# Other byte offsets for the operands that TensorE streams, in a two-block fp32 model

## The edit

The order of the buffers stays. The unused room between them changes in size: 192 bytes in place of 64 behind `high`, 320 behind `ln_last`, 64 behind `ap`, 320 behind `xp`. Counted from the start of `ring`, the buffers from `h` to `par2` and from `xc` on move from 64 to 192 bytes past a multiple of 512, and those from `pt` to `xp` from 320 to 192. `ring` itself starts 128 bytes past a multiple of 512, by the change's own words, so the moving operands lie 320 bytes past one after the change (before: 192 or 448), and the weights 128 past before and after. In the feed-forwards the three slots of `hid`, `hidlo` and `hidhi` were side by side; now the third starts 320 bytes later, which puts it 128 bytes past a multiple of 512.

```diff
-    half_line = lambda k: sb(f"half_line{k}", 16)
-    half_line(0)
+    def room(name, n):
+
+        sb(name, n)
+    room("past_high", 48)
     h, hparts = typed_twice("h", ND * S)
...
     m.ln_last = sb("ln_last", 16)
-    half_line(1)
+    room("past_ln_last", 80)
     pt, ptr = typed_twice("pt", 4096)
     ap_ = sb("ap", ND * (S + TAPS_A - 1))
-    half_line(2)
+    room("past_ap", 16)
     ac, acr = typed_twice("ac", ND * S)
     xp, xp_parts = typed_twice("xp", NXB * (S + TAPS_B - 1))
-    half_line(3)
+    room("past_xp", 80)
     xc, xc_parts = typed_twice("xc", NXB * S)
...
     m.silu = tiles(pt[:, 0:768], 3)
-    m.hid, m.hidlo = tiles(pt[:, 768:1536], 3), tiles(ptr[:, 768:1536], 3)
-    m.hidhi = tiles(ptr[:, 1536:2304], 3)
+    slots = lambda a, places: [a[:, at:at + S] for at in places]
+    HID, HIDHI = (768, 1024, 1360), (1664, 1920, 2256)
+    m.hid, m.hidlo, m.hidhi = slots(pt, HID), slots(ptr, HID), slots(ptr, HIDHI)
...
                 for n in range(ND):
-                    x = product3(mm, ps[:, n // 2, (n % 2) * S:(n % 2 + 1) * S], m, i, n, m.hidhi[:, f % 3],
-                                 m.hidlo[:, f % 3], start=False, stop=last, skip_group_check=True)
+                    x = product3(mm, ps[:, n // 2, (n % 2) * S:(n % 2 + 1) * S], m, i, n, m.hidhi[f % 3],
+                                 m.hidlo[f % 3], start=False, stop=last, skip_group_check=True)
...
-                act(m.hidhi[:, f % 3], m.hid[:, f % 3], ACT.Copy).then_inc(sem["hidhi"], 1)
+                act(m.hidhi[f % 3], m.hid[f % 3], ACT.Copy).then_inc(sem["hidhi"], 1)
...
-                tt(m.hid[:, f % 3], ps[:, b, S:2 * S], m.silu[:, f % 3], ALU.mult).then_inc(sem["hid"], 1)
+                tt(m.hid[f % 3], ps[:, b, S:2 * S], m.silu[:, f % 3], ALU.mult).then_inc(sem["hid"], 1)
...
-                tt(m.hidlo[:, f % 3], m.hid[:, f % 3], m.hidhi[:, f % 3], ALU.subtract)\
+                tt(m.hidlo[f % 3], m.hid[f % 3], m.hidhi[f % 3], ALU.subtract)\
                     .then_inc(sem["hidlo"], 1)
```

More of the change, by code:

```diff
@@ L2860, in hidden @@
             v.wait_ge(sem["relu"], at("relu", fk + 1))
-            tt(m.hid[:, f % 3], m.silu[:, f % 3], m.silu[:, f % 3], ALU.mult).then_inc(sem["hid"], 1)
+            tt(m.hid[f % 3], m.silu[:, f % 3], m.silu[:, f % 3], ALU.mult).then_inc(sem["hid"], 1)
         def hidden_low(f, fk):
             v.wait_ge(sem["hidhi"], at("hidhi", fk + 1))
-            tt(m.hidlo[:, f % 3], m.hid[:, f % 3], m.hidhi[:, f % 3], ALU.subtract)\
+            tt(m.hidlo[f % 3], m.hid[f % 3], m.hidhi[f % 3], ALU.subtract)\
                 .then_inc(sem["hidlo"], 1)
```

## What the kernel has to compute

```python
def swiglu_ffn(u, w_gate, w_up, w_down):
    return (jax.nn.silu(u @ w_gate) * (u @ w_up)) @ w_down

# first block, for each of 2 layers
        u = modulate(h, mod[:, 0, 0], mod[:, 0, 1])
        y = swiglu_ffn(u, ffn_w_gate[l, 0], ffn_w_up[l, 0], ffn_w_down[l, 0])
        h = layer_norm(DN_ALPHA * h + MACARON_WEIGHT * mod[:, 0, 2] * y, ln_g[l, 0], ln_b[l, 0])
...
# second block, for each of 2 layers
    x = x + mixed @ w_out
    u = jax.nn.relu(rmsnorm(x, norm_ffn) @ w_ff1)
    return x + (u * u) @ w_ff2
```

## The kernel as it stood

| | |
|---|---|
| median of 3 runs | 2650.83 us (2647.97 to 2651.24) |
| the profiled execution's own time | 2644.98 us |
| its span | 2642.9 us |
| PE busy | 2535.6 us (96%) |
| DVE busy | 1854.6 us (70%) |
| ACT busy | 1249.0 us (47%) |
| POOL busy | 1000.1 us (38%) |
| granted TensorE clock, mean | 0.989 of full speed |
| chain that ended last | PE 82%, DVE 9%, ACT 3%, POOL 3% |

### One profiled run, no edit

How to read it: one execution, slowest core, us unless ns; L and a number is a source line. 1 busy time by engine, 2 the same in 40 slices (tenths; PEclk the granted TensorE clock), 3 DMA queues, 4 the chain that set the end, 5 groups by cost and what they waited for, 6 DMA issues and landing times.

```text
span 2642.9 us, 51832 instructions
## 1 busy us (share of the span) xinstructions
PE 2535.6 (96%) x19834; PEld 2395.2 (91%) x19834; DVE 1854.6 (70%) x2870; ACT 1249.0 (47%) x2067; POOL 1000.1 (38%) x588
## 2 busy tenths in 40 slices
PE   3999999999999999999999999999998999998999
PEld 3999999888889989989998878999988999988999
DVE  6775899566685686669985766775856676766676
ACT  2444456245554454444542555444554444554444
POOL 2433987200033233369860000333640344640344
PEclk9999999899999999999999999999999999999999
DMA  8775874333477678767642325775433556534564
GB/s 332 254 270 178 275 229 143 104 99 109 138 268 241 181 244 272 239 221 234 197 135 87 99 97 204 261 243 152 152 112 121 158 184 187 151 118 124 156 186 132
DMA packets 131493, 481.31 MB, mean 182 GB/s; under 512 B 14848, under 2 KB 14848, under 8 KB 130560
## 3 DMA queue, kind: packets, MB, share of 16 engines
q1 hardware_dynamic: 107280, 389.12, 46.8%
q0 software_dynamic: 23040, 83.90, 8.8%
q10 hardware_dynamic: 1008, 6.00, 0.6%
HBM read 475.82 MB, written 3.15 MB: 181 GB/s over the span
## 4 chain that ended last, share of the span: by engine, by line
PE 82%; DVE 9%; ACT 3%; POOL 3%; DVEq 2%; issue 1%; DMA 0%; SPq 0%; ACTq 0%; POOLq 0%
PE ps L457 21%; PE ps L459 20%; PE ps L458 20%; PE ps L709 4%; PE ps L563 2%; DVE ps L1659 2%; POOL eb L2034 1%; POOL ring_parts L1982 1%; PE ps L511 1%; PE ps L939 1%; PE ps L468 1%; DVE eb L1400 1%; PE ps L471 1%; PE ps L469 1%; DVE ring_parts L1452 1%
## 5 line engine op out<-in xcount | busy, mean ns | idle before, releaser
L458 PE MATMUL ps<-u_parts,high 128*128 128x256 f32 x3808 | 1064.7, 280 | 0.0
L458 PEld LDWEIGHTS ps<-u_parts,high 128*128 128x128 f32 x3808 | 717.2, 188 | 0.4
L1073 ACT ACTIVATE high<-ring 128x1024 fp32r<-128x1024 f32 x461 | 485.6, 1056 | 387.9 <-PE ps L459 352.7
L457 PE MATMUL ps<-ac_parts,high 128*128 128x256 f32 x1952 | 546.8, 280 | 10.5 <-DVE ring_parts L1452 7.0
L459 PE MATMUL ps<-ac_parts,ring_parts 128*128 128x256 f32 x1952 | 544.7, 279 | 0.0
L1987 POOL TENSOR_TENSOR ring_parts<-ring,high 128x1024 fp32r<-128x1024 f32 x88 | 225.9, 2567 | 466.1 <-ACT high L1073 466.1
L457 PE MATMUL ps<-h_parts,high 128*128 128x256 f32 x1328 | 378.7, 285 | 7.0 <-POOL ring_parts L1982 5.5
L457 PEld LDWEIGHTS ps<-ac_parts,high 128*128 128x128 f32 x1952 | 366.5, 188 | 13.1 <-DVE ring_parts L1452 9.1
L459 PE MATMUL ps<-h_parts,ring_parts 128*128 128x256 f32 x1328 | 372.2, 280 | 0.0
L1982 POOL TENSOR_TENSOR ring_parts<-ring,high 128x1024 fp32r<-128x1024 f32 x138 | 332.0, 2416 | 94.1 <-ACT high L1073 92.8
L459 PEld LDWEIGHTS ps<-ac_parts,ring_parts 128*128 128x128 f32 x1952 | 366.1, 188 | 0.0
(11 more groups left out here) (475 smaller groups left out, 5044.1 us busy)
## 6 DMA issues: line engine op xcount, KB each, us to landing
ring<-stream_dram SPq DMA_DIRECT2D x736, 512.0 KB, 3.6
xc<-ada_dram POOLq DMA_DIRECT2D x84, 512.0 KB, 5.7
z<-ada_dram POOLq DMA_DIRECT2D x36, 512.0 KB, 6.7
qr<-ada_dram POOLq DMA_DIRECT2D x36, 512.0 KB, 6.1
h_aside<-ac ACTq DMA_DIRECT2D x2, 1024.0 KB, 4.0
eb<-ada_dram POOLq DMA_DIRECT2D x4, 512.0 KB, 5.1
h<-h_aside ACTq DMA_DIRECT2D x2, 1024.0 KB, 6.2
conb<-con_dram ACTq DMA_DIRECT2D x1, 1032.0 KB, 7.7
```

Source lines behind the costliest of these rows:

```text
L457: mm(out, hi, xh, start=start, stop=False, **kw)
L458: mm(out, hi, xl, start=False, stop=False, **kw)
L1073: act(high_of(m, i), chunk_of(m, i), ACT.Copy).then_inc(made, 1)
```

## Expected

It took TensorE's back-to-back 128x256 products to bound the kernel. 2650.8 us, no gain from the new place, plus 1 us for the third slot gave about 2652 us, 8 times in 10 between 2618 and 2666.

## Timing with the edit

| | before | after |
|---|---|---|
| median | 2651.03 us (2647.97 to 2651.91, 4 runs) | 2614.52 us (2610.04 to 2616.67, 4 runs) |
| span of the profiled execution | 2642.9 us | 2610.5 us |
| PE busy | 2535.6 us | 2496.9 us |
| DVE busy | 1854.6 us | 1854.8 us |
| ACT busy | 1249.0 us | 1249.9 us |

A forecast was written before the change was run, and what follows sets the result against it.

The forecast's parts named there:

- What bounds the kernel: Feed-forwards and mixers' projections: TensorE starts 128x256 products without idle time at 2.4 GHz; chain of waits 82% on PE.
- The failed step: Moving tiles at 320 past a multiple of 512: likeliest 117.8 ns per product, as at 192 and 448, so no gain.
- two stretches: Kernel before: 24 pt_parts products (448 past) at 117.9 ns each; 27 cmp_parts and u_parts products (192 past) at 117.8 ns.
- The third slot, taken as a cost of 0 to 6 us: Third slot of hid, hidlo, hidhi: some 1216 products, 0 to 5 ns more each; 1 us taken.
- The other side: Some 16,000 products: new place eases a clash of moving and stationary reads by 2 ns, near 2619 us; faster 0.33.
- The groups in which it saw most of these products: Profile groups of 3 x 1216 products, cited for the third slot and for most of the some 16,000 products.

## Review

### Why the prediction was wrong

The prediction was no change (2652 us), and the kernel became 1.4% faster (2614.5 us). The cause is the spacing of TensorE's products: 12849 of 16412 followed one another at 113.3 ns after the change, and 1552 before, when most stood at 117.8 ns. That is worth 50 us, of which some 18 us came back as longer gaps, dearer third slots and other work on PE, some of it at 1.2 GHz.

- **What bounds the kernel: right.** TensorE does, 96% busy before and after, and only its busy time moved (2535.6 to 2496.9 us); VectorE's, ScalarE's and GpSimd's stayed within 2.3 us.
- **The failed step: that a moving tile 320 bytes past a multiple of 512 would cost what one 192 or 448 past costs, 117.8 ns.** It was read from two stretches that both ran at 117.8 ns, and taken as what a place costs. But the same trace had 24 products in 2.72 us, 113.3 ns each, at 300 us, with the moving tiles at 192. A product's spacing isn't fixed by its place. A stream of products takes a level when it starts behind a wait and nearly always keeps it: in the kernel before, none of 127 unbroken streams changed its level; in the kernel after, one did without a third slot, behind a gap of 122 ns. The place sets how often the fast level comes up. With all moving tiles at 192 past a multiple of 512, 21 of 127 streams ran at 113 ns, as few as before the change (22 of 127), and the time was 0.9978 of before (0.9955 to 1.0001). With all at 320 it was 84 of 130 streams in one trace and 76 of 128 in another, and 0.9895 (0.9861 to 0.9929) and 0.9933 (0.9911 to 0.9956) of the time before, on two chips.
- **The third slot, taken as a cost of 0 to 6 us: right as a cost, but the slot does more.** Its products take 119 to 120 ns (some 1150 products), some 2.5 us more in all than at 117.8 ns. But a stream that passes through this slot leaves it on a level that goes with the other tiles' place: at 113 ns in 48 of 48 passages with the others at 320, at 118 ns in 48 of 48 with the others at 192 and 448. So with the old places the third slot alone made the kernel slower, 1.003 (1.0016 to 1.0043). With the new place it brings slow streams to the fast level: twelve streams that a wait starts in a third slot had no pair at 113 ns in either trace with that slot at 320, and ran at 113 ns behind the slot in both traces of the kernel after, which is 16.0 us less for them, the slot's own cost included. On one chip the whole kernels differ by as much: 2617.05 us after, and 2633.39 us with the third slot at 320.
- **The other side was named; that its time came near is partly luck.** The prediction's counter-case had 2 ns less for each of 16,000 products, 32 us, and 2619 us. Measured were 4.4 ns less for 11,300 of them, and a net 32 us in the profiled executions only because 18 of the 50 us came back, which the counter-case didn't have. Its chance was set low on the two stretches. The groups in which it saw most of these products hold 6240 of the 16,412, which is not most.
- **The main cause** of the 36 us is thus the place 320, which makes 113.3 ns a level that streams often take, together with a third slot elsewhere, which puts slow streams on it. The place alone gives about half of it on the chip that ran both (0.9933, beside 0.9872 for both together) and rather more on another (0.9895); the slot alone gives a loss (1.003).

What stays open is why these levels exist and why 320 favours the fast one. That reads of moving and stationary tiles meet in SBUF would fit, but no run here shows it: the weights stayed 128 bytes past a multiple of 512 in every run, so the moving tiles' own place and their distance from the weights changed together. Moving the weights instead, other places of the third slot, and all moving tiles at 448 weren't tried.

### What to carry to other kernels

Read the distance between starts of back-to-back matmuls, not their durations, and read it over the whole trace: two stretches at one value don't show that there is only one. Where it has several levels, count how many products sit on each, and see whether a stream changes level in mid-course or only behind a wait; the byte places of the moving tiles, all of them or one in passing, are then a thing to try, with no instruction added. A kernel whose streams can take either level may also scatter more: the runs of a batch lay 19 to 20 us apart with all tiles at 320, and 5 to 7 us apart with the third slot elsewhere (four to six runs each). The kernel before, mostly on one level, spread over 18 us in 19 runs, so the clock and the waits have a part in this too. One run or one trace says little.

### What was not expected of the hardware

A 128x256 fp32r product with a weight load of its own has three spacings at full clock here, 113.3, 117.8 and 120 ns, and a stream holds one of the first two for up to some 1480 products in a row (117.8 ns in the kernel before, 113.3 ns with all tiles at 320). The Trainium skill, "TensorE: Matmul & The Clock Gate", section "Back-to-back issue gap", gives 262 cycles for 256 columns, by estimate 109.2 ns at 2.4 GHz, for isolated matmuls, and says that in a stream with weight loads matmul and weight load both set the spacing. That all three spacings lie above 109.2 ns fits the second, but no run here separates the two operations.

The place of the moving tile counted: products of the third slot took 113.3 or 117.8 ns with their moving tile 320 bytes past a multiple of 512, and 119.6 to 120.0 ns behind a wait with it 128 past, as the weights lie. The same page of the Trainium skill, section "Step-by-step: what each phase is for", says that TensorE reads moving and stationary operands through two independent ports. Taken as a rule that one read can't slow the other, it would leave the distance between the two tiles without effect. The runs here show an effect of the place and can't tell it from one of the distance.
